# Gain and gate rows through DRAM, a reordered expert selection, and down bias and scatter inside the gate/up stream

### What does this kernel compute?

```python
x_lat = x_lat + m_l[2] * (mix_l @ w_out[i])
h_l = _modulate(_rmsnorm(x_lat, norm_ffn_g[i]), m_l[3], m_l[4])
f_l = moe_ffn(h_l.reshape(-1, D_MODEL), router_w[i], router_b[i], exp_w_gu[i], exp_b_gu[i],
              exp_w_dn[i], exp_b_dn[i]).reshape(x_lat.shape)
x_lat = x_lat + m_l[5] * f_l
return _rmsnorm(x_lat, final_g)

# moe_ffn: top 4 experts of each token, softmax over their logits, then for each expert
gu = xb @ w_gu[e] + b_gu[e]
gate = jnp.minimum(gu[:, 0::2], SWIGLU_LIMIT)
up = jnp.clip(gu[:, 1::2], -SWIGLU_LIMIT, SWIGLU_LIMIT)
act = (up + 1.0) * gate * jax.nn.sigmoid(SWIGLU_ALPHA * gate)
return act @ w_dn[e] + b_dn[e]
```

### Which lines change?

The norm gain and the last gate go to DRAM as vectors and come back as broadcast rows by GpSimd's DMA queue; the matmuls that made them are gone. The last adaLN part (`at5`) is turned before the logits are folded, and finished on DVE while GpSimd takes the root. The normalisation of the gates moves behind the block counts, and their turn (`pgT`) behind the first pair of gate/up chunks. The first block's bias is issued before the first gather. The item tables (`it0`, `ids`) are made between later pairs. Half of the down bias is applied in the first block after its gather, the other half in the last block behind its second pair of gate/up chunks, and that block's scatter of the previous block behind its first pair.

```diff
-BANK_OF = {"g2r": 0, "cB": 2, "ar5": 1, "lgs": 2, "lg": 3, "at5": 3, "pos": 0, "cnt": 1, "pgT": 2, "start": 0, "it0": 2, "ids": 2}
+BANK_OF = {"cB": 2, "ar5": 1, "lgs": 2, "at5": 3, "lg": 0, "pos": 3, "cnt": 2, "start": 2, "pgT": 2, "it0": 2, "ids": 2}
...
@@ GpSimd
+            pool.wait_ge(S("g2_ready"), 1)
+            pool.dma_start(g2_dram.rearrange("(k p) -> p k", p=P), g2, allow_slow_non_contiguous=True
+                           ).then_inc(S("g2_stored"), 16)
+            pool.wait_ge(S("g2_stored"), 16)
+            pool.wait_ge(S("s5_done"), 1)
+            for h in range(2):
+                pool.dma_start(g2row[64 * h:64 * h + 64, :], g2_dram[512 * h:512 * (h + 1)].unsqueeze(0).to_broadcast([64, 512])
+                               ).then_inc(S("g2row_in"), 16)
...
+            pool.wait_ge(S("g5_ready"), 1)
+            pool.dma_start(g5_dram.rearrange("(k p) -> p k", p=P), mod[:, 40:48, 0], allow_slow_non_contiguous=True
+                           ).then_inc(S("g5_stored"), 16)
+            pool.wait_ge(S("g5_stored"), 16)
+            for h in range(2):
+                pool.dma_start(g5row[64 * h:64 * h + 64, :], g5_dram[512 * h:512 * (h + 1)].unsqueeze(0).to_broadcast([64, 512])
+                               ).then_inc(S("g5row_in"), 16)
+            pool.dma_start(g5low, g5_dram[0:512].unsqueeze(0).to_broadcast([NE, 512])).then_inc(S("g5row_in"), 16)
@@ ScalarE
-            act.wait_ge(S("s5_done"), 1)
-            copy_out("g2r", g2row, bank("g2r"))
@@ VectorE
             link(v.tensor_scalar(ms, lgb[:, :, 32], 1.0 / D, EPS, ALU.mult, ALU.add), "ms_ready")
+            mod_out(5, 6)
+            dve.sem_inc(S("g5_ready"), 1)
...
-            link(v.reciprocal(zsum, zsum))
-            link(mul(gate, gate, zsum.unsqueeze(2).to_broadcast([P, 2, NE])))
-
-            mod_out(5, 6)
...
             link(v.tensor_scalar(nb[w3, 1:2], nb[w3, 0:1], 0.0, None, ALU.is_gt), "nb_ready")
+            link(v.reciprocal(zsum, zsum))
+            link(mul(gate, gate, zsum.unsqueeze(2).to_broadcast([P, 2, NE])), "gate_ready")
...
-            swiglu(1)
-            gathered(2)
+            dve.wait_ge(S("bias_in"), 48)
+            dve.wait_ge(S("rows_cleared"), 1)
+            dve.wait_ge(S("g5row_in"), 48)
+            w64 = slice(2 * NE, 3 * NE)
+            mul(bdn[w64, 0:512], bdn[w64, 0:512], g5low)
+            mul(bdn[w64, 512:1024], bdn[w64, 512:1024], g5row[w64, :]).then_inc(S("bdn_ready"), 1)
             ring.wait_filled(dve, "ids")
             emptied(v.tensor_copy(ids[0:1, :], bank("ids")[0:1, 0:NIDS]), "ids")
             dve.sem_inc(S("ids_ready"), 1)
+            swiglu(1)
+            gathered(2)
             turned(2)
-            dve.wait_ge(S("bias_in"), 48)
-            dve.wait_ge(S("rows_cleared"), 1)
-            dve.wait_ge(S("g5_full"), 1)
-            w64 = slice(2 * NE, 3 * NE)
-            mul(bdn[w64, 0:512], bdn[w64, 0:512], psum[w64, 0, :])
-            v.tensor_copy(g5row, psum[:, 1, :]).then_inc(S("g5_copied"), 1)
-            dve.wait_ge(S("g5_copied"), 1)
-            mul(bdn[w64, 512:1024], bdn[w64, 512:1024], g5row[w64, :]).then_inc(S("bdn_ready"), 1)
@@ TensorE
             ring.mark_filled(logits(3))
-            pe.wait_ge(S("g2_ready"), 1)
-            b = start("g2r")
-            for k in range(KT):
-                ins = mm(b[64 * (k // 4):64 * (k // 4) + 64, P * (k % 4):P * (k % 4 + 1)],
-                         g2[:, k:k + 1].to_broadcast([P, 64]), ident, start=True, stop=True, skip_group_check=True)
-            ring.mark_filled(ins)
+            ada_turn(5)
...
-            ada_turn(5)
...
+            pe.wait_ge(S("bias_in"), 48)
+            for name in ("lg", "ar5"):
+                ring.wait_emptied(pe, name)
+            bias(lambda rows: con("first")[rows, :].to_broadcast([NE, CAP]))
             pe.wait_ge(S("z_copied"), 4)
-            ring.wait_emptied(pe, "at5")
             gather(1)
...
             turn_gathered(1)
-            pe.wait_ge(S("posm_ready"), 1)
+            def first_in(c):
+                return loaded[c], 16 * (USES[c] + 1)
+
+            pe.wait_ge(S("hg_ready"), 1)
+            for c in range(2):
+                gate_up(c, first_in(c))
+            pe.wait_ge(S("gate_ready"), 1)
             b = start("pgT")
...
-            pe.wait_ge(S("bias_in"), 48)
-            for name in ("cnt", "start"):
-                ring.wait_emptied(pe, name)
-            bias(lambda rows: con("first")[rows, :].to_broadcast([NE, CAP]))
...
+            for c in range(6, KT):
+                gate_up(c, first_in(c))
+            gather(2)
+            pe.wait_ge(S("bdn_ready"), 1)
+            down_bias(0)
             ring.wait_emptied(pe, "ids")
             turn_acts(1)
             turn_gathered(2)
-            pe.wait_ge(S("gu_emptied"), 2)
-            for k in range(4):
-                mm(psum[2 * NE:3 * NE, 0, P * k:P * (k + 1)], mod[:, 40 + k, 0:1].to_broadcast([P, NE]), ident,
-                   start=True, stop=True, skip_group_check=True)
-            for k in range(KT):
-                ins = mm(psum[64 * (k // 4):64 * (k // 4) + 64, 1, P * (k % 4):P * (k % 4 + 1)],
-                         mod[:, 40 + k, 0:1].to_broadcast([P, 64]), ident, start=True, stop=True,
-                         skip_group_check=True)
-            ins.then_inc(S("g5_full"), 1)
...
                 if more:
                     gather(it + 2)
-                else:
-                    down_bias()
-                    pe.wait_ge(S("y_ready"), it + 1)
-                pe.wait_ge(S("gt_ready"), it + 1)
-                scatter(0)
-                if not more:
-                    scatter(1).then_inc(S("sc_full"), 1)
+                    pe.wait_ge(S("gt_ready"), it + 1)
+                    scatter(0)
                 turn_acts(it + 1)
...
-            pe.wait_ge(S("bdn_ready"), 1)
             block_of(1, second_gates_up, second_in)
...
                         gate_up(c, later_in(c))
+                        if c == 1 and not more:
+                            pe.wait_ge(S("y_ready"), it + 1)
+                            pe.wait_ge(S("gt_ready"), it + 1)
+                            scatter(0)
+                            scatter(1).then_inc(S("sc_full"), 1)
+                        if c == 3 and not more:
+                            down_bias(1)
```

More of the change, by code:

```diff
@@ L183 @@
        ("cB", "dve"), ("ar5", "act")]
-    + [("lgs", "act"), ("g2r", "act"), ("lg", "dve"), ("at5", "dve"), ("pos", "dve"), ("cnt", "dve"), ("start", "dve"), ("pgT", "dve"), ("it0", "dve"),
+    + [("lgs", "act"), ("at5", "dve"), ("lg", "dve"), ("pos", "dve"), ("cnt", "dve"), ("start", "dve"), ("pgT", "dve"), ("it0", "dve"),
        ("ids", "dve")]
 )
-BANK_OF = {"g2r": 0, "cB": 2, "ar5": 1, "lgs": 2, "lg": 3, "at5": 3, "pos": 0, "cnt": 1, "pgT": 2, "start": 0, "it0": 2, "ids": 2}
+BANK_OF = {"cB": 2, "ar5": 1, "lgs": 2, "at5": 3, "lg": 0, "pos": 3, "cnt": 2, "start": 2, "pgT": 2, "it0": 2, "ids": 2}
 TURNED_FIRST = ("ar1", "at0", "at1")
@@ L444, in backbone @@
         g2row, g5row = proj[:, 768:1280], proj[:, 1280:1792]
+        g5low = mixT[2 * NE:3 * NE, 2:4, :].rearrange("p k t -> p (k t)")
+        g2_dram, g5_dram = (nc.dram_tensor(n_, (D,), F32).ap()
+                            for n_ in ("norm_gain", "last_gate"))
         wout23 = {2: cvb[:, 0:SLOT].rearrange("p (a c) -> p a c", a=2),
@@ L1596, in _ @@
             link(v.tensor_scalar(nb[w3, 1:2], nb[w3, 0:1], 0.0, None, ALU.is_gt), "nb_ready")
+            link(v.reciprocal(zsum, zsum))
+            link(mul(gate, gate, zsum.unsqueeze(2).to_broadcast([P, 2, NE])), "gate_ready")
             link(add(nb[w3, 5:6], nb[w3, 0:1], con("own", 3 * NE)[:, 0:1]))
             link(sub(nb[w3, 6:7], nb[w3, 5:6], con("first", 3 * NE)))
-            ring.wait_emptied(dve, "g2r")
+            dve.wait_ge(S("g2row_in"), 32)
             gathered(1)
@@ L1604, in _ @@
             turned(1)
-            ring.wait_filled(dve, "pgT")
-            emptied(v.tensor_copy(posgT, bank("pgT")[2 * NE:3 * NE, :]), "pgT")
             link(v.tensor_scalar(Et[w3, :], con("items", 3 * NE), nb[w3, 2:3], None, ALU.subtract))
@@ L1611, in _ @@
             link(mul(Eb[wp, :], Et[wp, :], Em[wp, :]))
+            ring.wait_filled(dve, "pgT")
+            emptied(v.tensor_copy(posgT, bank("pgT")[2 * NE:3 * NE, :]), "pgT")
             link(add(Em[w3, :], Em[w3, :], con("pair", 3 * NE)), "E_ready")
@@ L2117, in _, with down_bias @@
             ins.then_inc(S("z_full"), 1)
-            ada_turn(5)
[L2120 to L2125, removed]
+            def down_bias(a):
+                for h in range(2):
+                    mm(facc[:, a, h, :], gatT[:, P * a:P * (a + 1)], bdn[:, 512 * h:512 * (h + 1)], start=False,
+                       stop=False, skip_group_check=True)
             pe.wait_ge(S("sel_ready"), 1)
@@ L2227, in _ @@
             ring.mark_filled(ins)
-            pe.wait_ge(S("bias_in"), 48)
-            for name in ("cnt", "start"):
```

(6 more changed lines are left out.)

### What did one profiled run look like?

One profiled execution on the slowest core, in us unless ns is written; L12 is line 12 of the kernel. 1 busy time (PEld: TensorE's weight loads), 2 busy tenths in 40 slices (PEclk: granted clock), 3 DMA queues, 4 the chain that ended last, 5 costly groups with the idle time before them and its releaser, 6 DMA issues.

```text
span 1213.9 us, 15782 instructions
## 1 busy us (share of the span) xinstructions
PE 1141.8 (94%) x6285; PEld 471.8 (39%) x6286; DVE 388.5 (32%) x838; ACT 124.9 (10%) x219; POOL 45.5 (4%) x80
## 2 busy tenths in 40 slices
PE   4999989999999999999999999999999999999996
PEld 2467867844333333333333333333333333333322
DVE  1799988232222222222222222222222222222212
ACT  3233442120000000000000000000000000000001
POOL 1224020000000000000000000000000000000000
PEclk9899999999999999999999999999999999999999
DMA  9838777967999999999999599999999999999993
GB/s 364 250 90 109 204 282 298 404 277 308 380 430 428 429 429 428 429 427 429 429 428 429 219 431 430 427 429 429 427 431 428 428 430 426 430 428 430 429 425 167
DMA packets 52494, 452.87 MB, mean 373 GB/s; under 512 B 9316, under 2 KB 18066, under 8 KB 27762
## 3 DMA queue, kind: packets, MB, share of 16 engines
q1 hardware_dynamic: 47712, 445.78, 88.6%
q0 software_dynamic: 2512, 4.97, 2.6%
q10 hardware_dynamic: 2242, 1.73, 0.5%
HBM read 450.13 MB, written 2.33 MB: 373 GB/s over the span
## 4 chain that ended last, share of the span: by engine, by line
PE 53%; DMA 39%; DVE 5%; SPq 1%; issue 1%; ACT 0%; DVEq 0%; POOL 0%; ACTq 0%; POOLq 0%
DMA arena<-in_exp_w_gu_dram 38%; PE psum L2185 23%; PE psum L2205 9%; PE psum L1748 6%; PE psum L1684 3%; PE psum L2056 2%; DMA arena<-in_ada_w_dram 2%; PE psum L2174 1%; PE psum L1709 1%; PE psum L2162 1%; PE psum L1840 1%; SPq L567 1%; DVE small L1582 1%; DVE small L1585 1%; DVE small L1578 1%
## 5 line engine op out<-in xcount | busy, mean ns | idle before, releaser
L2185 PE MATMUL psum<-arena,small 128*64 128x512 f32 x2080 | 461.8, 596 | 32.2 <-DMA arena<-in_exp_w_gu_dram 32.2
L2185 PEld LDWEIGHTS psum<-arena,small 128*64 128x64 f32 x2080 | 143.1, 137 | 347.7 <-issue 282.6
L2205 PE MATMUL psum<-arena,small 128*64 128x512 f32 x1056 | 234.2, 595 | 0.0
L1578 DVE TENSOR_SCALAR small<-psum 128x512 f32<-128x512 f32 x33 | 22.8, 692 | 444.4 <-PE psum L2185 444.4
L2205 PEld LDWEIGHTS psum<-arena,small 128*64 128x64 f32 x1056 | 73.7, 137 | 155.6 <-issue 155.6
L967 ACT ACTIVATE small<-small 128x512 f32<-128x512 f32 x33 | 20.8, 630 | 825.5 <-DVE small L1578 825.5
L1020 DVE TENSOR_TENSOR small<-psum,features 128x512 f32<-128x512 f32 x33 | 22.8, 691 | 242.6 <-PE psum L2205 242.6
L1748 PE MATMUL psum<-features,arena 128*128 128x256 f32 (+1 forms) x240 | 77.6, 484 | 0.0
L2174 PE MATMUL psum<-small 64*128 64x512 f32 x264 | 74.0, 639 | 0.8 <-DVE small L1020 0.8
L2146 PE MATMUL psum<-features,ext 128*64 128x512 f32 x264 | 63.9, 606 | 1.2 <-DVE ext L1591 1.2
L1748 PEld LDWEIGHTS psum<-features,arena 128*128 128x128 f32 x240 | 45.8, 192 | 29.3 <-issue 25.9
(11 more groups left out here) (368 smaller groups left out, 780.9 us busy)
## 6 DMA issues: line engine op xcount, KB each, us to landing
arena<-in_exp_w_gu_dram SPq DMA_DIRECT2D x126, 2048.0 KB, 23.3
arena<-in_exp_w_dn_dram SPq DMA_DIRECT2D x64, 2048.0 KB, 21.5
arena<-in_ada_w_dram SPq DMA_DIRECT2D x24, 1024.0 KB, 9.8
arena<-in_w_in_dram SPq DMA_DIRECT2D x8, 1024.0 KB, 11.0
arena<-s_lags POOLq DMA_DIRECT2D x16, 128.0 KB, 9.7
arena<-in_w_out_dram SPq DMA_DIRECT2D x2, 1024.0 KB, 15.9
const<-in_exp_w_gu_dram SPq DMA_DIRECT2D x1, 2048.0 KB, 16.0
features<-in_exp_w_gu_dram SPq DMA_DIRECT2D x1, 2048.0 KB, 13.2
```

Source lines behind the costliest of these rows:

```text
L1578: v.tensor_scalar(eg2, gu[:, :, :, 0], LIMIT, None, ALU.min).then_inc(S("gclip_ready"), 1)
L2185: ins = mm(psum[q, b_, :], hg[:, c % 4, c // 4, :], slot(c)[:, at_:at_ + 512] if w is None else w[:, at_:at_ + 512], start=False, stop=(c ...
L2205: ins = mm(psum[q, 3, :], aT[:, j % 4, j // 4, :], slot(8 + c)[:, 1024 * a + 512 * h:1024 * a + 512 * (h + 1)], start=(j == 0), stop=(j == ...
```

### How fast was the old version?

| | before |
|---|---|
| median of 3 runs | 1216.23 us (1211.83 to 1217.15) |
| profiled execution, its own time | 1215.77 us |
| span of the profiled execution | 1213.9 us |
| TensorE (PE) busy | 1141.8 us, 94% |
| VectorE (DVE) busy | 388.5 us, 32% |
| ScalarE (ACT) busy | 124.9 us, 10% |
| mean DMA rate | 373 GB/s, of 452.87 MB |
| chain that ended last | PE 53%, DMA 39%, DVE 5% |

### What was predicted before the run?

TensorE was taken to pace the expert stage at first, with later gate/up pairs waiting for weights. Gains of 1.0, 0.5, 2.7 and 0.8 us, in sum 5.0 us, led to 1211.2 us, range 1206.5 to 1218.5.

### Faster or slower?

The kernel now needs 0.57% more time.

| | before | after |
|---|---|---|
| median | 1215.42 us (1211.83 to 1217.15, 7 runs) | 1221.62 us (1219.70 to 1225.55, 7 runs) |
| ratio | | 1.0057, 95% interval 1.0045 to 1.0069 |
| span of the profiled execution | 1213.9 us | 1219.8 us |
| TensorE busy | 1141.8 us | 1142.1 us |
| chain that ended last | PE 53%, DMA 39%, DVE 5% | PE 53%, DMA 39%, DVE 5% |

A forecast was written before the change was run, and what follows sets the result against it.

The forecast's parts named there:

- the two DRAM round trips should end before their readers: Norm-gain and gate rows: stores and loads finish before use; no term in the sum, no row for 4-byte elements.
- The strongest way to a slow outcome: Before the first SwiGLU: late gate row, vector waits, clock drops under both down passes; +8 us, 1224 us; slower 0.10.
- 1.0 us for an earlier gather: Selection: no gain turn, fold about 0.8 us sooner, bias in the wait before the first gather; 1.0 us gained.
- 0.5 us from the clock: First block's gather: a filled wait may keep the clock up for its eight matmuls; about 0.5 us back.
- 2.7 us behind the first gate/up: First block: down follows the activation turn after about 2.1 us instead of 4.7; gain 2.7 us.
- 0.8 us won, after 0.6 given back for the clock: Last block: scatter and half the bias go into waits; net 1.4 us, less 0.6 for a clock drop.
- the weight queue follow TensorE: Expert stage: TensorE's gains before the second block's down matmuls move the queue and all later waits by as much.

### Why was the prediction wrong?

The forecast was 1211.2 us, in a range of 1206.5 to 1218.5, against the 1216.23 us known then; the changed kernel took 1221.62 us, 0.57% more than before (0.45% to 0.69%; before was 1215.42 us over seven runs).

**The main cause.** The change was slower because of the norm gain's store to DRAM: it writes 1,024 elements of 4 bytes while the last mixer weights are being fetched, and these land late. In the 4 us stretches behind it the weights came at 255 and 152 GB/s instead of 432 and 422; from 208 to 220 us the DMA engines were nearly as busy as before (shares of 1.26, 0.92 and 0.71 against 1.02, 1.00 and 0.98). Over the five stretches from 208 to 228 us the rate was lower by 177, 270, 49, 83 and 151 GB/s, together 2.9 MB, or 6.8 us of transfers at 430 GB/s. The output projection's transfer that TensorE needs first landed 22.9 us after its issue instead of 15.0, TensorE stood bare for 6.48 us, and the 48 matmuls behind the wait took 12.00 us instead of 10.52 at a mean granted clock of 0.83 (232 to 240 us; 1.00 before). From 205 us to the end of the logits the change lost 8.1 us. The kernel before with this store alone took 1219.99 us, 0.52% over its own time (0.38% to 0.67%). With the same 4 KB stored from eight partitions, 512 bytes in a row each, it took 1214.45 us, no difference that can be measured (0.9987 to 1.0008). With the norm gain made by matmuls again, the changed kernel took 1213.46 us. With the store alone, too, the weights lost 2.6 MB up to 235 us at the same share of busy time (13.15 MB at 78.5% against 15.79 MB at 79.2%), and 7.0 us were lost up to the end of the logits; in that profile 3.3 us came back before the first down pass, since its clock stayed at 1.00. What makes the weights' packets slower behind such a store isn't shown.

Along the two profiled executions the sum is: 8.1 us lost from 205 us to the logits, 1.9 won up to the first down pass, 0.6 won up to the last DMA wait of the block before the last, 1.0 lost behind it, 6.6 in all; the changed kernel was 0.8 us ahead at 205 us, so it reached the final scatter 5.8 us later.

The Trainium skill, DMA: Bandwidth & Descriptors, section "Rules for kernel authors", says that a last dimension which isn't contiguous becomes one descriptor per element and should be rearranged. The runs here agree: 4 KB took 12.4 us to land in single elements and 5.9 us in runs of 512 bytes. The Trainium skill, DMA: Bandwidth & Descriptors, section "Issuing engines are not separate DMA queues" says that transfers started by different engines run on the same sixteen engines and interleave; the fallen rate of the weight queue behind a GpSimd store agrees.

**The step that failed: "the two DRAM round trips should end before their readers".** The forecast's sum had no term for the two stores and loads of the rows; it put them at nothing on this ground, and had no row for elements of 4 bytes. It asked only whether the row would be late for its own reader. It wasn't: the rows were loaded from 216.5 us on and first used behind the gather at 262 us. The question left out was who else needed the DMA engines then. Before the change the projection's next part began at 226.12 us without any wait, though its weights had been issued at 209.75 us and took 15.0 us to land, until about 224.7 us: the transfer had 1.4 us of slack, and the rows that say so were in the trace of before. It then took 7.9 us longer, and 7.9 less 1.4 is the wait of 6.5 us. In place of the nothing of the forecast stand these 8.1 us in the head. The strongest way to a slow outcome was also named wrongly, as a late gate row; VectorE took that row up at 277.73 us without a wait, 5.8 us ahead of the first SwiGLU.

**Selection: 1.0 us for an earlier gather and 0.5 us from the clock.** The forecast took 1.0 us for the matmuls and the bias that move out of the gather's way, and 0.5 us because a filled wait might keep the clock up. From the logits' end to the gather the changed kernel takes 8.32 us instead of 9.65, so 1.3 us came. The clock gave nothing back and took more: the gather still needed 3.62 us, and the first gate/up pair behind it 5.35 us instead of 3.65. The granted clock was 0.54 from 259.3 to 262.3 us, 1.00 in the 3 us after, in which TensorE was busy for only 1.50 us, and 0.53 in the next 3 us. So the term +0.5 was in truth -1.7 us. In the changed kernel with the norm gain made by matmuls that pair took 5.35 us too, and again with the last block's order put back as well. The change filled the wait before the gather, but with the gate turn and the bias moved away a new wait of 0.85 us stands before this pair.

**The first block: 2.7 us behind the first gate/up.** The matmuls that made the gate's rows stood between the activation turn and the down pass of this block, and the forecast took 2.7 us for their going. From the turn to the down pass it now takes 1.95 us instead of 4.69; 2.74 us, as forecast, but more than half of the size is owed to the clock of that profile. These are the gate-row matmuls before, then in the kernel before with the store alone, which runs the same instructions here:

```profile
280.08 1.92 PE L2261 MATMUL psum<-const,mod 128*32 128x128 f32 x8
281.93 1.90 PE L2264 MATMUL psum<-const,mod 128*64 128x128 f32 x13
```

```profile
285.86 1.06 PE L2266 MATMUL psum<-const,mod 128*32 128x128 f32 x8
286.85 1.25 PE L2269 MATMUL psum<-const,mod 128*64 128x128 f32 x13
```

At a granted clock of 1.00, as in the second, the old order takes 3.14 us from turn to down pass, and only 1.2 us would be saved; the first had 0.65 and 0.78 from 279.05 to 285.05 us. And the turn itself does not come as early as the forecast had it: counted from the end of the logits it starts after 36.6 us instead of 35.8, where 1.5 us less was expected. The lower clock on the first pair accounts for 1.7 us of that gap; the rest is in the small item matmuls between the pairs and in the half down bias, 1.8 us, which now stands where 2.05 us lay between the second gather and the turn (the activations were ready at 286.4 us, the half bias ended at 287.0). In all, logits to down pass took 38.58 us, 1.9 us less than in the profile before and not 4.2; with the norm gain made by matmuls 39.70 us, 0.8 less. The old order at a clock of 1.00 took 37.27 us, less than either. An estimate for the new order at that clock is 35.2 us, 38.58 less 1.7 each for the gather (3.62 against 1.94) and the first pair (5.35 against 3.65), but in none of its three profiles did the clock stay up there.

**The last block: 0.8 us won, after 0.6 given back for the clock.** The forecast took 1.4 us for moving the scatter and half the bias into the gate/up pairs' waits, and 0.6 us off for a clock drop in the gap that they leave. The stage from the last DMA wait of the block before to the final scatter takes 50.94 us instead of 49.91, so it lost 1.0 us. The sign was wrong because the clock's term was too small. The moved matmuls left TensorE bare for 2.84 us before the last activation turn; then the turn took 1.13 us (0.75 before), the gate spread 1.97 (1.07) and the down pass 8.55 (7.09), 2.7 us together instead of 0.6. This is the granted clock there, in the table by stage of the kernel after (the third number from the end; before it stand the stretch, its length and the engines' busy times, TensorE's first, behind it DMA share and GB/s):

```profile
1194.50:1196.50 2.00, 0.05 (x2) 0.00 (x0) 1.86 (x3) 0.63 (x1) 0.00 (x0) 1.00 1.06 451
1196.50:1198.50 2.00, 1.10 (x4) 0.73 (x4) 0.91 (x3) 0.00 (x0) 0.00 (x0) 0.71 0.58 246
1198.50:1200.50 2.00, 1.25 (x5) 0.29 (x4) 0.00 (x0) 0.58 (x1) 0.00 (x0) 0.50 0.02 8
1200.50:1202.50 2.00, 2.00 (x6) 0.53 (x6) 0.91 (x2) 0.00 (x0) 0.00 (x0) 0.50 0.00 0
1202.50:1204.50 2.00, 2.00 (x8) 0.56 (x6) 0.00 (x0) 0.00 (x0) 0.00 (x0) 0.58 0.00 0
```

TensorE was busy for 0.05 us of the first stretch, and two stretches later it ran at 0.50, the 1.2 GHz level, until some way into the down pass. The Trainium skill, TensorE: Matmul & The Clock Gate, section "What's actually happening", says that the throttled rate is the default and activity releases it; the trace agrees, with the fall behind the bare gap and 1.00 again from 1204.5 us on, inside the down pass. With scatter and half bias back behind the gate/up chunks the same stage took 48.23 us: they fill the wait for the activations, which is there in any case, and keep the clock at 1.00. What pays in the last block is that half of the bias has left it, 1.98 us of matmuls of which 1.7 us show; moving the rest into the gate/up pairs cost 2.6 us. That kernel, with the norm gain by matmuls as well, took 1211.33 us, 0.9976 of before (0.9965 to 0.9986): faster. That this is the forecast for the whole change, 1211.2 us, is in part chance: its profile has 0.8 us less up to the first down pass and 1.7 us less in the last block, where the forecast had 4.2 and 0.8.

**The step that held.** The forecast had the weight queue follow TensorE. Whatever shifts TensorE before the second block's down pass moves the weight queue, and through it every later wait, by as much: 4.97 us late at the queue's transfers of 319.86 us became 4.77 us late at the last DMA wait of the block before the last, 840 us on.

### What carries over to other kernels?

Before a small transfer is put beside a saturated queue, count its elements and not its bytes, and look in the trace for the next load whose reader starts without a wait: its slack is what the small transfer may cost. A vector spread one element per partition might be turned by TensorE first and stored in a few long runs; the long runs cost nothing here, but the turn before them was not run. Independent matmuls are worth most in the waits on other engines that can't be removed; taken out of such a wait and put where TensorE already keeps up with the DMA, they leave a bare gap, and the clock falls under the work behind it.

### What did the runs show of the hardware?

- A 4 KB store in 1,024 elements of 4 bytes displaced about 2.6 MB of large transfers, 6 us of all sixteen engines at 430 GB/s, and about 2.9 MB with the row loads behind it. The profile puts the time on the large transfers' packets and 0.2% of the engines' time (185 to 235 us) on the queue of the store; in runs of 512 bytes the same bytes displaced nothing that can be measured.
- The clock's fall is not fixed to a piece of code. The kernel before and the kernel before with the store alone run the same instructions from the logits on, with the idle times around the gather and the turn equal to 0.05 us, but the first gather took 3.58 us in one profile and 1.94 us in the other, and the span from the logits' end to the first down pass 40.52 and 37.27 us. A term for the clock in one stage has an uncertainty of about 3 us here, more than most of what the change moved.
- Profiled executions also differ in when the head of the kernel ends: with the same code up to there, the logits were done at 239.22 us in one kernel and at 243.03 us in another (the two with the norm gain by matmuls). Distances within a stage are to be compared, not positions. What makes the head vary was not looked into.
